# Moving the sample tokens' expert sums and the closing of the rows into the last prompt stage of a hybrid decoder step

**Profiler page.** How to read it: one execution, slowest core, us unless ns; L and a number is a source line. 1 busy time by engine, 2 the same in 40 slices (tenths; PEclk the granted TensorE clock), 3 DMA queues, 4 the chain that set the end, 5 groups by cost and what they waited for, 6 DMA issues and landing times. The chain is left out here.

```text
span 4300.9 us, 46129 instructions
## 1 busy us (share of the span) xinstructions
PE 3665.9 (85%) x17517; PEld 2809.0 (65%) x17517; DVE 2921.7 (68%) x4347; ACT 820.4 (19%) x1223; POOL 1958.0 (46%) x1097
## 2 busy tenths in 40 slices
PE   4468996546999779669989999999889999999993
PEld 1146885423223567469878888888768887888881
DVE  5417963473777221359957766777379999999994
ACT  0012221321000221022111111111122232222320
POOL 1113467200766023124222222233179999999992
PEclk8668998577999789879999999999989999999997
DMA  8874333104322223332279999999699999999987
GB/s 329 297 260 131 109 105 130 41 10 165 127 106 79 70 81 118 117 109 79 95 291 420 416 422 422 422 422 422 265 359 355 362 347 354 352 353 360 346 298 256
DMA packets 245729, 1054.39 MB, mean 245 GB/s; under 512 B 31441, under 2 KB 96465, under 8 KB 159233
## 3 DMA queue, kind: packets, MB, share of 16 engines
q1 hardware_dynamic: 164202, 521.35, 33.4%
q0 software_dynamic: 69216, 470.65, 27.6%
q10 hardware_dynamic: 12112, 59.74, 3.6%
HBM read 989.01 MB, written 66.83 MB: 245 GB/s over the span
## 5 line engine op out<-in xcount | busy, mean ns | idle before, releaser
L2653 PE MATMUL dgate_ps_h<-dense_hT,dgate_u 128*128 128x256 f32 x3712 | 819.9, 380 | 1.5 <-DMA dgate_u<-in_peer_u_tiles 1.4
L2653 PEld LDWEIGHTS dgate_ps_h<-dense_hT,dgate_u 128*128 128x128 f32 x3712 | 699.0, 191 | 94.0 <-DMA dgate_u<-in_peer_u_tiles 2.7
L2857 PE MATMUL peer_ps_y<-peer_vhigh,peer_whigh 128*128 128x512 f32 x1536 | 602.1, 392 | 49.6 <-POOL peer_vlow L2838 49.6
L2838 POOL TENSOR_TENSOR peer_vlow<-peer_v,peer_vhigh 128x1024 fp32r<-128x1024 f32 x192 | 601.4, 3139 | 27.9 <-ACT peer_vhigh L2886 20.7
L2857 PE MATMUL peer_ps_y<-peer_vlow,peer_whigh 128*128 128x512 f32 x1536 | 599.7, 390 | 0.0
L2857 PE MATMUL peer_ps_y<-peer_vhigh,peer_wlow 128*128 128x512 f32 x1536 | 599.6, 390 | 0.0
L2626 DVE CUSTOM_DVE_ANT_0 dgate_ring<-dgate_ring,dgate_h 128x2048 f32<-128x2048 f32 x192 | 437.6, 2288 | 162.2 <-DMA dgate_ring<-in_peer_u,experts 162.1
L2587 POOL DMA_INDIRECT dgate_ring<-in_peer_u,experts x192 | 227.9, 1187 | 596.2 <-DVE peer_dots L2626 582.6
L2917 DVE SCALAR_TENSOR_TENSOR peer_acc<-peer_ring,peer_weight,peer_acc 128x2048 f32<-128x2048 f32 x127 | 404.8, 3187 | 1.5
L2886 ACT CAST peer_vhigh<-peer_v 128x1024 fp32r<-128x1024 f32 x256 | 269.6, 1054 | 672.1 <-PE peer_ps_y L2857 649.4
L2857 PEld LDWEIGHTS peer_ps_y<-peer_vhigh,peer_whigh 128*128 128x128 f32 x1536 | 289.6, 189 | 117.1 <-POOL peer_vlow L2838 57.0
(11 more groups left out here) (465 smaller groups left out, 5108.6 us busy)
## 6 DMA issues: line engine op xcount, KB each, us to landing
peer_v<-in_peer_v SPq DMA_DIRECT2D x256, 512.0 KB, 6.1
dgate_u<-in_peer_u_tiles SPq DMA_DIRECT2D x116, 1024.0 KB, 9.9
ada_w<-in_w_ada SPq DMA_DIRECT2D x32, 2048.0 KB, 18.0
ada_w<-in_w_ada SPq DMA_DIRECT2D x32, 1024.0 KB, 7.4
ins_w<-in_w_in POOLq DMA_DIRECT2D x32, 916.0 KB, 7.0
inp_raw<-in_w_in SPq DMA_DIRECT2D x64, 458.0 KB, 3.3
scratch_gate_tab<-peer_acc ACTq DMA_DIRECT2D x6, 4096.0 KB, 19.1
peer_g<-scratch_gate_tab SPq DMA_DIRECT2D x32, 768.0 KB, 7.8
```

The costliest lines, as they stand in the source:

```text
L2653: ins = nc.tensor.matmul(ps_h[tile % 2][:, 0:DT], u[tile % NU][:, k, :], dense_hT[:, k, :], start=(k == 0), stop=(k == KD - 1))
L2838: nc.gpsimd.tensor_tensor(low[n % NL][:, :], v[n % NR][:, :], high[n % NH][:, :].bitcast(F32), ALU.subtract).then_inc(low_by_pool, 1)
L2857: last = nc.tensor.matmul(ps_y[number % BANKS][:, :], w[w_part][:, j, t * P:(t + 1) * P], (high[n % NH], low[n % NL])[v_part][:, q * 512:( ...
```

**Old kernel.**

| what | value |
|---|---|
| time, median of 3 runs | 4298.21 us (4291.2 to 4313.04) |
| the profiled execution: its time | 4302.76 us |
| the profiled execution: its span | 4300.9 us |
| PE busy | 3665.9 us, 85% |
| DVE (VectorE) busy | 2921.7 us, 68% |
| POOL (GpSimd) busy | 1958.0 us, 46% |
| ACT (ScalarE) busy | 820.4 us, 19% |
| DMA, mean over the span | 245 GB/s |

**Reference program.**

```python
def peer_block(x, w_q, sub_keys1, sub_keys2, u_tab, v_tab):
    ...   # e: the 8 x 16 chosen experts of a token, sc: their scores
    g = jax.nn.softmax(sc, axis=-1)
    hid = jax.nn.gelu(jnp.einsum('td,thkd->thk', x, u_tab[e]).astype(jnp.float32))
    return jnp.einsum('thk,thkd->td', (g * hid).astype(x.dtype), v_tab[e])

def trunk_layer(x, c, ...):
    ...
    h2 = modulate(rms_norm(x, norm2_g), shift2, scale2)
    x = x + gate2[:, None, :] * peer_ffn(h2, *peer_params)
```

**Change tried.**

`peer_prompt` becomes `peer_last`, and `peer_finish` and `peer_sample` go away as stages. The ring of seven buffers takes the sixteen sample gathers after the last prompt gather, with the same rule for when a buffer is free; the eighth and later ones stand in GpSimd's queue between pieces of closing. The buffers of `g` and `early` become the gates and the sample's row buffers once the weights are done; the buffers of `v` become `x2` once their tiles are used; `h` is loaded anew with the sample rows. GpSimd closes the left half of tiles 1 to 3 and all of tile 0, VectorE the right half of tiles 1 to 3. The sample's matmuls write four groups of 32 rows of one bank, one group for each 512 columns, instead of 8 rows in four banks. The final sample operations then have the form 128 x 512 instead of 8 x 2048.

```diff
-def peer_prompt(nc, a, experts, gates, gate_tab, hid_tab, dots, acc, tab_stored, hid_stored, h_rows):
+def peer_last(nc, a, experts, gates, gate_tab, hid_tab, dots, acc, tab_stored, hid_stored, h_rows, place_s, gate_s, x2_rows, m_rows, y_p, y_s):
...
+    HALF = D // 2
+    G2 = 5 * D
+    ROWS = 32
+    ALL = GATHERS + 2 * PEER_HEADS
...
-        g = [st.sb(f"g{b}", [P, PIECES, FOUR, PIECE]) for b in range(2)]
-        early = st.sb("early", [P, FOUR, DT])
+        ge = st.sb("ge", [P, 2 * PIECES * FOUR * PIECE + FOUR * DT])
+        g_len = PIECES * FOUR * PIECE
+        g = [ge[:, b * g_len:(b + 1) * g_len].rearrange("p (c i n) -> p c i n", c=PIECES, i=FOUR) for b in range(2)]
+        early = ge[:, 2 * g_len:].rearrange("p (e n) -> p e n", e=FOUR)
+        gate2 = ge[:, 0:D]
+        x2_s, gate2_s, y_row = (ge[:, D + m * 512:D + (m + 1) * 512] for m in range(3))
+        weight_s = st.sb("weight_s", [P, PEER_HEADS])
+        of_row = st.sb("of_row", [P, ROWS])
+        spread = st.sb("spread", [P, PEER_HEADS, ROWS])
...
-        v = [st.sb(f"v{b}", [P, WIDE]) for b in range(NR)]
+        v_all = st.sb("v", [P, NR, WIDE])
+        v = [v_all[:, b, :] for b in range(NR)]
+        x2 = [v_all[:, 2 * t:2 * t + 2, :].rearrange("p b n -> p (b n)") for t in range(NP_TILES)]
...
+            sp.wait_ge(dots_ready, 1)
+            for b in range(NB):
+                sp.dma_start(h[b * PK:(b + 1) * PK, :], h_rows[SEQ + b:SEQ + b + 1, :].to_broadcast([PK, D])).then_inc(h_s_loaded, 16)
+            sp.wait_ge(w_low, QUADS)
+            sp.dma_start(gate2, m_rows[0:1, G2:G2 + D].to_broadcast([P, D])).then_inc(gate_loaded, 16)
+            for q in range(4):
+                c0 = q * 512
+                sp.dma_start(x2_s[ROWS * q:ROWS * q + NB, :], x2_rows[SEQ:NT, c0:c0 + 512]).then_inc(row_loaded, 16)
+                sp.dma_start(gate2_s[ROWS * q:ROWS * q + NB, :], m_rows[1:NC9, G2 + c0:G2 + c0 + 512]).then_inc(row_loaded, 16)
+            for t in range(NP_TILES):
+                for n in (UNITS * ROUNDS - NR + 2 * t, UNITS * ROUNDS - NR + 2 * t + 1):
+                    sp.wait_ge(*low_done(n))
+                sp.dma_start(x2[t], x2_rows[t * P:(t + 1) * P, :]).then_inc(x2_loaded[t], 16)
+            sp.wait_ge(row_ready, 1)
+            for q in range(4):
+                sp.dma_start(y_s[:, q * 512:(q + 1) * 512], y_row[ROWS * q:ROWS * q + NB, :]).then_inc(y_stored, 16)
+            sp.wait_ge(y_stored, 16 * (4 + 1 + 2 * SUMMED))
...
                 r = n % RING
+                if n >= GATHERS:
+                    m = n - GATHERS
+                    table, place = (a["peer_u"], place_s[:, m:m + 1]) if m < PEER_HEADS else (a["peer_v"], place_s[:, m - PEER_HEADS:m - PEER_HEADS + 1])
+                else:
+                    table, c = (a["peer_u"], AHEAD + n) if n < FROM_U else (a["peer_v"], n - FROM_U)
+                    place = experts[:, 0, c:c + 1]
                 if n >= RING:
-                    pool.wait_ge(used[r], n // RING)
-                pool.indirect_dma_start(ring[r][:, :], None, table, bass.IndirectOffsetOnAxis(
-                    ap=experts[:, 0, c:c + 1], axis=0)).then_inc(gathered[r], 16)
+                    if n - RING >= GATHERS + PEER_HEADS:
+                        pool.wait_ge(pairs_summed, n - RING - GATHERS - PEER_HEADS + 1)
+                    else:
+                        pool.wait_ge(used[r], n // RING)
+                pool.indirect_dma_start(ring[r][:, :], None, table, bass.IndirectOffsetOnAxis(ap=place, axis=0)).then_inc(gathered[r], 16)
...
             for n in range(UNITS * ROUNDS):
-                while sent < min(GATHERS, PER * (n - 4) // UNITS + RING):
+                while sent < min(ALL, PER * (n - 4) // UNITS + RING):
                     gather(sent)
                     sent += 1
                 if n % UNITS not in BY_DVE:
...
-            while sent < GATHERS:
+            while sent < GATHERS + RING:
                 gather(sent)
                 sent += 1
+
+            own = Own(pool, pool_done)
+
+            def gate_part(t, c0, c1):
+                own(nc.gpsimd.tensor_tensor(acc[:, t, c0:c1], acc[:, t, c0:c1], gate2[:, c0:c1], ALU.mult))
+                pool.wait_ge(x2_loaded[t], 16)
+                nc.gpsimd.tensor_tensor(x2[t][:, c0:c1], x2[t][:, c0:c1], acc[:, t, c0:c1], ALU.add).then_inc(out_ready_pool, 1)
+
+            pool.wait_ge(gate_loaded, 16)
+            pool.wait_ge(left_whole, 1)
+            for t in range(1, NP_TILES):
+                gate_part(t, 0, HALF)
+                while sent < min(ALL - 1, GATHERS + RING + 3 * t):
+                    gather(sent)
+                    sent += 1
+            pool.wait_ge(first_whole, 1)
+            gate_part(0, 0, HALF)
+            gather(ALL - 1)
+            gate_part(0, HALF, D)
...
+            pe.wait_ge(spread_ready, 1)
+            pe.wait_ge(y_read, (SUMS * ROUNDS - 1) // BANKS * BANKS + 1)
+            for n in range(PEER_HEADS):
+                m = GATHERS + PEER_HEADS + n
+                pe.wait_ge(gathered[m % RING], 16 * (m // RING + 1))
+                for q in range(4):
+                    last = nc.tensor.matmul(ps_y[0][ROWS * q:ROWS * q + ROWS, :], spread[:, n, :], ring[m % RING][:, q * 512:(q + 1) * 512],
+                                            start=(n == 0), stop=(n == PEER_HEADS - 1))
+                last.then_inc(pairs_summed, 1)
...
+            act.wait_ge(dotted_s, 1)
+            nc.scalar.activation(weight_s[:, :], dots_s[:, :], ACT.Gelu_apprx_tanh).then_inc(hidden_s, 1)
+
+            def leave(t, c0, c1):
+                act.dma_start(y_p[t * P:(t + 1) * P, c0:c1], x2[t][:, c0:c1]).then_inc(y_stored, 16)
+
+            for t in range(1, NP_TILES):
+                act.wait_ge(out_ready_pool, t)
+                leave(t, 0, HALF)
+            for t in range(1, NP_TILES):
+                act.wait_ge(out_ready_dve, t)
+                leave(t, HALF, D)
+            act.wait_ge(out_ready_pool, NP_TILES + 1)
+            leave(0, 0, D)
...
-            for s in range(SUMS):
+            dve.wait_ge(used[(GATHERS - 1) % RING], (GATHERS - 1) // RING + 1)
+            dve.sem_inc(first_whole, 1)
+            dve.wait_ge(y_read, SUMS * (ROUNDS - 1))
+            dve.sem_inc(left_whole, 1)
+            dve.wait_ge(h_s_loaded, 16 * NB)
+            for n in range(PEER_HEADS):
+                m = GATHERS + n
+                dve.wait_ge(gathered[m % RING], 16 * (m // RING + 1))
+                V.tensor_tensor_reduce(ring[m % RING][:, :], ring[m % RING][:, :], h[:, :], 1.0, 0.0, ALU.mult, ALU.add,
+                                       dots_s[:, n:n + 1]).then_inc(used[m % RING], 1)
+            for n in range(1, PEER_HEADS):
+                m = GATHERS + n
+                dve.wait_ge(used[m % RING], m // RING + 1)
+            dve.sem_inc(dotted_s, 1)
+            dve.wait_ge(gate_loaded, 16)
+            for s in range(3):
+                add(ROUNDS - 1, s)
+            dve.wait_ge(hidden_s, 1)
+            own(V.tensor_tensor(weight_s[:, :], weight_s[:, :], gate_s[:, :], ALU.mult))
+            dve.wait_ge(rows_known, 3)
+            for n in range(PEER_HEADS):
+                own.go(V.tensor_scalar(spread[:, n, :], of_row[:, :], weight_s[:, n:n + 1], None, ALU.mult))
+            dve.wait_ge(dve_done, own.k)
+            dve.sem_inc(spread_ready, 1)
+            for s in range(3, SUMS):
                 add(ROUNDS - 1, s)
             dve.wait_ge(y_read, SUMS * ROUNDS)
-            dve.wait_ge(used[(GATHERS - 1) % RING], GATHERS // RING)
-def peer_finish(nc, acc, x2_rows, m_rows, y_rows, together):
...
-def peer_sample(nc, a, place, gate, h_rows, x2_rows, m_rows, y_rows, together, beside):
...
+            for t in range(1, NP_TILES):
+                own(V.tensor_tensor(acc[:, t, HALF:], acc[:, t, HALF:], gate2[:, HALF:], ALU.mult))
+                dve.wait_ge(x2_loaded[t], 16)
+                V.tensor_tensor(x2[t][:, HALF:], x2[t][:, HALF:], acc[:, t, HALF:], ALU.add).then_inc(out_ready_dve, 1)
+            dve.wait_ge(row_loaded, 16 * 8)
+            dve.wait_ge(pairs_summed, PEER_HEADS)
+            own(V.tensor_tensor(y_row, ps_y[0][:, :], gate2_s, ALU.mult))
+            own(V.tensor_tensor(y_row, y_row, x2_s, ALU.add))
+            dve.sem_inc(row_ready, 1)
...
-            peer_prompt(nc, a, experts, gates, gate_tab, hid_tab, dots, acc, tab_stored, hid_stored, h2_rows)
-            with Together(nc) as both:
-                beside = peer_finish(nc, acc, x2_rows, m_rows, y_p[0], both)
-                peer_sample(nc, a, place_s, gate_s, h2_rows, x2_rows, m_rows, y_s.rearrange("b s n -> (b s) n"), both, beside)
+            peer_last(nc, a, experts, gates, gate_tab, hid_tab, dots, acc, tab_stored, hid_stored, h2_rows, place_s, gate_s,
+                      x2_rows, m_rows, y_p[0], y_s.rearrange("b s n -> (b s) n"))
```

(64 more changed lines are left out.)

**Predicted.** The last 94 us were taken as bound by the chain of peer_u gathers, then TensorE. Terms: 35 + 3 - 5 = 33 us, from 4298 to about 4265; predicted 4264 us, range 4249 to 4278.

**After the run.** Change in run time: -0.71%.

| what | before | after |
|---|---|---|
| time, median of 5 runs | 4298.21 us (4291.2 to 4313.04) | 4269.86 us (4261.25 to 4275.16) |
| the profiled execution: its time | 4302.76 us | 4261.25 us |
| the profiled execution: its span | 4300.9 us | 4259.4 us |
| POOL busy | 1958.0 us | 1996.5 us |
| DVE busy | 2921.7 us | 2928.8 us |

The kernel became faster: the ratio of the times is 0.9929, 95% interval 0.9912 to 0.9946. That is 28 us by the medians, and 23 to 38 us by the interval. The two spans differ by more, 41.5 us, because the profiled execution of after is the fastest of its five. VectorE's four additions of the last-but-one round start at 4170.53 us before and at 4162.70 us after, so 7.8 us of the 41.5 arise before the first sample gather is issued (4177.96 us after); of all that the change adds, only the eight loads of `h` go out earlier, from 4157.82 us.

What follows compares the result with a forecast made beforehand.

Steps and rivals of the forecast that it cites:

- main cause: At the kernel's end: sample gathers and loads start under the main loop's last transfers, so TensorE starts 35 us earlier.
- The first dot product: Sample part on VectorE: first dot expected near 4202 us, where it started at 4232.4 before.
- The step that failed: Sample part: dots end near 4222, then about 5 us until TensorE starts near 4227, not 4262.5; 35 us gained.
- The forecast's chain: Sample part: peer_u gathers, dots, gelu, additions and spread, then TensorE for 29.7 us; VectorE's closing lies outside it.
- The term that made up for it: Sample matmuls on TensorE: left at 29.7 us from a clock of 0.50; possible overlap of four column groups not counted.
- The small terms: Last two VectorE operations gain 3 us; against it 3 us for three more gathers and 2 us for semaphores.
- The rival for a slower time: GpSimd's waits hold back peer_v gathers and last loop units, eight 6 us pieces in series, end about 4325; slower 0.02.

**Why the prediction came out as it did.**

The kernel took 4298.2 us before and 4269.9 us after, 28 us less; 4264 us was forecast (the terms add up to 4265), within a range of 4249 to 4278. The direction and the main cause held. Two steps between were wrong by more than 10 us each, in opposite directions, and the end was set by another path than the one forecast, so the close sum is partly luck. Points of time below are counted from the start of the main loop's last matmul. From there to the end of the span, the tail, it was 94.8 us before and 61.1 us after.

**The main cause was named rightly.** The forecast said that the gain is the start: sample gathers and loads under the end of the main loop, where the transfers idled (DMA share 0.07 in those 20 us before, 1.01 after). With the gathers and loads held until the loop's end and all else of the change kept, the kernel took 4300.0 us, a ratio to before of 0.9994 [0.9979, 1.0009]. The whole measured gain hangs on the early start. In one run each, holding back the loads alone cost 20.1 us of the tail and holding back the gathers alone 10.4. With both held, the tail grew by 30.7 us. That is the worth of the early start in the changed kernel's order, where the eighth `peer_u` gather and all of `peer_v` wait behind a piece of closing that needs the gate and `x2`. The kernel before had no such order, and a late start without it was not tried.

**The first dot product came as forecast.** It was to start near 4202 us, against 4232.4 before. It ran 3.3 us ahead of the loop's last matmul, which is 4202.9 us by the clock of the trace before.

**The step that failed: "TensorE starts near 4227, not 4262.5. That is 35 us gained."** Measured, TensorE's start moved from 56.4 to 33.9 us behind the last matmul, 22.5 us. The forecast had it 20.9 us behind, so TensorE started 13.0 us later than forecast. VectorE's dots and spreads were slowed while GpSimd ran its tensor operations of the closing. The eight dots took 25.2 us where the kernel before needed 18.3, the eight spreads 6.10 us. With all closing on VectorE, the dots took 2.29 us each and the spreads 1.27 us together, and TensorE started 8.6 us earlier: 3.8 us from the dots' end and 4.8 us from the spreads. The other 4.4 us of the 13.0 are the transfers. The forecast had the eighth `peer_u` gather go out 2.9 us and land 12.9 us behind the last matmul, and the dots end at 15.9. With all closing on VectorE that gather went out earlier, at 1.2 us, but took 18.0 us to land, at 19.2, and the dots ended at 21.5. From there to TensorE's start 3.8 us passed, where 5 were forecast.

The forecast had read from the row of the subtraction on GpSimd (3.5 us) only that GpSimd is slow, not that the two engines slow each other. The trace of the kernel before shows it in VectorE's weighted additions:

```profile
4183.30 8.89 DVE L2917 SCALAR_TENSOR_TENSOR peer_acc<-peer_ring,peer_weight,peer_acc 128x2048 f32<-128x2048 f32 x2
4195.54 4.80 DVE L2917 SCALAR_TENSOR_TENSOR peer_acc<-peer_ring,peer_weight,peer_acc 128x2048 f32<-128x2048 f32 x2
```

The first pair ran beside two subtractions of GpSimd (4182.99 to 4190.04 us) and took 8.89 us; for the second GpSimd was done (its last subtraction ends at 4194.45), and the pair took 4.80.

The Trainium skill, page "SBUF — State Buffer", section "SBUF: two separate sides", says that VectorE and GpSimd share one pair of ports by an exclusive lock, which a VectorE operation with two SBUF inputs also takes against GpSimd. The trace agrees for the dots, which have two such inputs: 4.41 us beside a GpSimd operation, 2.28 us beside gather issues.

**The path that set the end.** The forecast's chain goes over the dots and TensorE's start. In the trace of the changed kernel the chain that ended last (followed back from the last instruction to what released each) stays on GpSimd until the issue of the last `peer_v` gather, 41.6 us behind the last matmul; that gather landed 9.0 us later, and TensorE's last matmuls followed. Four pieces of closing took 25.1 us of GpSimd's time ahead of that issue. So TensorE's late start was not itself what the end waited for.

**The term that made up for it: "TensorE ... I leave it its 29.7 us; the four column groups might overlap, which I do not count."** They overlapped. The sample's matmuls spanned 18.7 us, and 7.5 us of that was waiting for gathers. With the four column blocks written to one group of rows, they took 29.2 us in one block and the tail grew by 9.4 us, to a kernel of 4280.8 us. There the chain that ended last does go over TensorE's start. The Trainium skill, page "TensorE: Matmul & The Clock Gate", section "Part 3: Packing small matmuls — row/col tiling", says that outputs at different groups of 32 PSUM partitions run concurrently. The trace agrees: the matmuls of one gather over all 2048 columns take 1.07 us at a granted clock of 1.00 and 1.94 us at 0.50, where they took 29.21 / 8 = 3.65 us in one group (granted clock 0.69 in the first 5 us, 1.00 after).

**The small terms.** The last two VectorE operations shrank from 4.6 to 1.4 us, where 1.5 was forecast. The 3 us for more gathers in GpSimd's queue at the loop's end did not appear: the last matmul starts 35.6 us after the additions of the round before in both traces. The 2 us at the very end were 3.0: from VectorE's last operation to the end of the span passed 4.0 us before and 7.0 after. Four stores are issued there instead of one, and that takes 2.17 us instead of 0.28, so 1.9 of the 3.0 us. What the rest is, the larger number of semaphores to clear or something else, was not tried.

**The sum of the tail**, term by term: dots end 28.1 us earlier (53.4 to 25.3), from there to TensorE's start 5.6 us more (3.0 to 8.6), matmuls 11.0 less (29.7 to 18.7), last operations 3.1 less, the very end 3.0 more. That gives 33.6 of the 33.7 us by which the tail shrank. The terms follow TensorE's path and are not independent: by the chain above, had TensorE started earlier, it would have waited longer for the last gathers, which GpSimd issued no sooner.

**What the closing on GpSimd brought.** The forecast said that taking half of the closing off VectorE shortens no link of the chain. It shortened none, and the part given to GpSimd even lengthened the chain. With all of it back on VectorE the kernel took 4261.9 us (ratio to before 0.9909 [0.9893, 0.9926], against 0.9929 [0.9912, 0.9946] with the change as made), and its tail was 53.9 us instead of 61.1. Two effects are in these 7.2 us: the slowed dots and spreads, and the last `peer_v` gather, which was issued 27.5 us behind the loop's last matmul instead of 41.6 behind pieces of closing. How they share the 7.2 us was not tried apart; the chain of the changed kernel passes only the second. With all closing on VectorE the chain passes the landing of the eighth `peer_u` gather, the spreads and then VectorE's closing itself. The intervals of the two times overlap; the difference rests on the traces.

**The rival for a slower time** (GpSimd's waits stretch the gathers until the kernel ends at 4325 us) did not come, but its mechanism was there: GpSimd's closing held back the `peer_v` gathers, TensorE waited 7.5 us for them, and the chain that ended last goes that way. The rival reckoned with eight pieces of 6 us. The diff gives GpSimd five, and they took 4.8 to 7.9 us each.

**What to carry to other kernels.**

Before joining stages, look for the window in which the transfers idle while an engine finishes: what can be loaded there without a new buffer is the gain, and shared loads (here `h`, the gate and `x2`, 6 MB) can be worth more than the gathers (here 7 MB), since everything waits for them. Work moved to GpSimd to relieve VectorE was not free here, and gathers issued from GpSimd should not stand behind its arithmetic. A step forecast too early by 13 us did not show in the time, as another path set the end: read the chain after the change, too, and not only the time. Where a matmul's output has at most 32 rows, its column blocks can be spread over four groups of 32 PSUM rows; here that cut TensorE's busy time from 29.2 to 11.2 us.

**What the runs showed of the hardware that was not expected.**

- A VectorE operation on 128x2048 with two inputs took 4.41 us beside GpSimd operations on 128x1024, and 2.28 us otherwise; GpSimd's own went from 2.35 to 4.28 us.
- Eight operations of 128x32 on VectorE, 1.27 us together, took 6.10 us beside GpSimd's tensor operations in the changed kernel.
- Issuing one gather took GpSimd 0.94 us where VectorE ran no dot, and 2.17 to 3.01 us beside dots, in the trace of the kernel before (4249.87 to 4260.33 us).
- While the loads of `h` and the gate, each of one row copied to many partitions, were among the transfers, DMA ran at a share above 1.00 but about half of the usual rate. With these loads held back until the loop's end, the windows show 415 GB/s before them and 211 and 175 with them (columns: busy time of PE, PEld, DVE, ACT, POOL, then granted clock, DMA share, GB/s); that the copied rows alone are the reason was not isolated.

```profile
4201.00:4206.00 5.00, 1.11 (x5) 0.57 (x4) 0.00 (x0) 0.00 (x0) 0.00 (x0) 0.82 1.01 415
4206.00:4211.00 5.00, 0.00 (x0) 0.00 (x0) 0.00 (x0) 0.00 (x0) 0.00 (x0) 0.50 1.03 211
4211.00:4216.00 5.00, 0.00 (x0) 0.00 (x0) 0.00 (x0) 0.00 (x0) 0.00 (x0) 0.50 1.04 175
```
